# Moving the first slope table behind the x tiles, and converting 124 instead of 108 expert slices ahead of use

### What is the reference?

```python
h = rms_norm(x, g_mix)
proj = h @ w_in                       # 2048 -> 8448: q/k/v of both branches, two gates
y_a = swa_attention(qa, ka, va, sinks) @ w_up_swa    # window 128, 16 heads, ALiBi slopes
y_b = moba_attention(qb, kb, vb) @ w_up_moba         # blocks of 256, top 3 past blocks
x = x + (sigmoid(gate_a) * y_a + sigmoid(gate_b) * y_b) @ w_out
h = rms_norm(x, g_ffn)
x = x + hierarchical_moe(h, ...)      # 16 experts of width 512: top group of 4, top 2 in it
```

### What does the change do?

The slope table of head 0 (`table`) waited in the scheduler for nothing when it was placed; it now comes after the high half of the 13th x tile has been transposed (`hT_hi`, 13), and later tables lose the dependence on a score. NCONV goes from 108 to 124, and with it the list of converted slices, their eight groups and the mix in the ring (68 cast, 124 plain). The number issued in the attention stage stays at 80 items. Of the rest, 34 instead of 28 go into the gate stage (three instead of two in its odd rounds 3 to 13), and 18 instead of 8 come after it; each of these 18 waits for two more column blocks of the output projection than the one before, beginning at four.

```diff
-NCONV = 108
+NCONV = 124
...
             if c == 0:
-                step("ACT", "table", "table", 0.4, [("table_mult", 4 * (h - 1)), ("score", u - 2)], [("table", h + 1)], h=h)
+                step("ACT", "table", "table", 0.4, [("table_mult", 4 * (h - 1)), ("hT_hi", 13)], [("table", h + 1)], h=h)
...
         for c in range(2, 16):
             w.wait_ge(sem["gate_proj"], 8 * (c - 1))
             load_gate(e, c)
-            m = 2
+            m = 3 if c % 2 == 1 and c < 15 else 2
             while m > 0 and todo:
                 what, j = todo.pop(0)
                 m -= 1 if what == "e" else 2
                 convert(e, what, j)
-        for what, j in todo:
+        for i, (what, j) in enumerate(todo):
+            w.wait_ge(sem["wo_mm"], 4 + 2 * i)
             convert(e, what, j)
         w.wait_ge(sem["wo_mm"], 64)
```

### What did one profiled run look like?

How to read it: one execution, slowest core, us unless ns; L and a number is a source line. 1 busy time by engine, 2 the same in 40 slices (tenths; PEclk the granted TensorE clock), 3 DMA queues, 4 the chain that set the end, 5 groups by cost and what they waited for, 6 DMA issues and landing times.

```text
span 1734.1 us, 29735 instructions; the slowest of 8 cores (1715.3 to 1734.1 us)
## 1 busy us (share of the span) xinstructions
PE 1542.2 (89%) x11134; PEld 1015.4 (59%) x11134; DVE 770.8 (44%) x1219; ACT 675.9 (39%) x1149; POOL 148.6 (9%) x286
## 2 busy tenths in 40 slices
PE   0779999999999997999999996998779998988994
PEld 0555545866677665444444455887657676656761
DVE  0664677335333432211122121344446865774665
ACT  1564698687665667111111100333222323323221
POOL 1001111101000000011111200001000010000100
PEclk9989999999999998999999998999899999999998
DMA  8648877799999998577788898235499698897996
GB/s 197 199 131 121 122 110 121 99 125 126 114 118 129 110 108 180 110 124 130 129 127 128 130 113 278 77 119 110 90 232 238 172 220 218 206 236 164 229 236 229
DMA packets 56417, 266.95 MB, mean 154 GB/s; under 512 B 9424, under 2 KB 9680, under 8 KB 48144
## 3 DMA queue, kind: packets, MB, share of 16 engines
q0 software_dynamic: 27168, 152.06, 60.6%
q1 hardware_dynamic: 29104, 112.92, 19.5%
HBM read 408.61 MB, written 73.40 MB: 278 GB/s over the span
## 4 chain that ended last, share of the span: by engine, by line
PE 73%; DMA 10%; DVE 9%; issue 3%; ACT 2%; DVEq 0%; SPq 0%; ACTq 0%
PE psum L984 13%; PE psum L1113 13%; DMA arena<-wbf 7%; PE psum L1217 6%; PE psum L1119 6%; PE psum L996 6%; PE psum L1133 6%; PE psum L1230 4%; DVE arena L1767 4%; PE psum L1065 3%; PE psum L1093 3%; PE psum L1182 2%; DMA arena<-const_f 2%; PE psum L1153 2%; DMA arena<-wobf 2%
## 5 line engine op out<-in xcount | busy, mean ns | idle before, releaser
L984 PE MATMUL psum<-arena 128*128 128x512 bf16 x1072 | 256.2, 383 | 2.5 <-ACT arena L1340 2.0
L1217 PE MATMUL psum<-arena 128*128 128x224 bf16 x2048 | 218.6, 260 | 20.0 <-DMA arena<-wbf 16.2
L1217 PEld LDWEIGHTS psum<-arena 128*128 128x128 bf16 x2048 | 196.7, 98 | 52.2 <-issue 25.1
L1113 PE MATMUL psum<-arena 128*128 128x512 bf16 x1024 | 226.2, 379 | 0.0
L1359 ACT ACTIVATE arena<-psum 128x512 bf16<-128x512 f32 x320 | 166.5, 580 | 63.6 <-PE psum L1065 52.9
L1113 PEld LDWEIGHTS psum<-arena 128*128 128x128 bf16 x1024 | 100.2, 98 | 120.6
L984 PEld LDWEIGHTS psum<-arena 128*128 128x128 bf16 x1072 | 101.6, 98 | 110.2 <-issue 12.5
L1767 DVE TENSOR_TENSOR arena<-psum,arena 128x1024 f32<-128x1024 f32 x128 | 150.0, 1220 | 5.6 <-PE psum L1242 4.3
L1516 DVE SCALAR_TENSOR_TENSOR arena<-psum,arena 64x512 bf16<-64x512 f32 (+1 forms) x121 | 90.7, 749 | 136.1 <-ACT arena L1328 126.9
L1230 PE MATMUL psum<-arena 128*128 128x512 bf16 x512 | 118.7, 381 | 20.3 <-DVE arena L1749 6.4
L1443 ACT ACTIVATE arena<-psum,arena 64x512 bf16<-64x512 f32 x128 | 87.4, 683 | 122.3 <-PE psum L1230 121.5
(11 more groups left out here) (169 smaller groups left out, 1776.5 us busy)
## 6 DMA issues: line engine op xcount, KB each, us to landing
wbf<-wexp POOLq DMA_DIRECT2D x108, 512.0 KB, 11.6
arena<-wbf SPq DMA_DIRECT2D x108, 512.0 KB, 13.8
arena<-wexp POOLq DMA_DIRECT2D x84, 512.0 KB, 10.8
arena<-win POOLq DMA_DIRECT2D x58, 512.0 KB, 8.9
arena<-xs SPq DMA_DIRECT2D x24, 1024.0 KB, 8.1
arena<-wobf SPq DMA_DIRECT2D x18, 1024.0 KB, 6.0
wobf<-wo POOLq DMA_DIRECT2D x8, 1024.0 KB, 16.3
arena<-wup POOLq DMA_DIRECT2D x16, 512.0 KB, 13.4
```

The costliest lines, as they stand in the source:

```text
L984: r = e.matmul(PS(s["bank"], 0, s["width"]), lhsT=wslot[slot][:, k, :], rhs=rhs, start=(k == 0), stop=(k == 15))
L1113: r = e.matmul(PS(bank), lhsT=wt[:, k, :], rhs=hTo[:, k, tl:tl + 512], start=(k == 0), stop=(k == 15))
L1217: r = e.matmul(PS(bank, f * 256, f * 256 + 4 * CAP), lhsT=Wv[:, k, :], rhs=X[:, k, e4 * 4 * CAP:(e4 + 1) * 4 * CAP], start=(k == 0), stop= ...
```

### What were the times without the change?

| | before |
|---|---|
| time, median of 3 runs | 1731.55 us (1730.58 to 1732.45) |
| profiled execution: time, span of its slowest core | 1735.75 us, 1734.1 us |
| TensorE matmul busy | 1542.2 us (89%) |
| VectorE, ScalarE busy | 770.8 us, 675.9 us |
| chain that ended last: TensorE, DMA, VectorE | 73%, 10%, 9% |
| casting queue (q0) / SyncE's queue (q1), share of the 16 DMA engines' span | 60.6% / 19.5% |
| TensorE matmul busy in the attention stage, 100 to 700 us | 570.2 us |
| DMA share, 700 to 800 / 950 to 1000 us (gate stage) | 0.68 / 0.87 |
| issue to landing in the head: gmix_bc (issued at 1.51 us) / const_f (issued at 4.97 us) | 10.8 us / 30.2 us |
| conversions of expert slices / plain loads / cast loads | 108 / 108 / 84 |

### What happened to the run time?

Run time went up by 1.3%.

The kernel became slower: 1761.54 us as the median of six runs (1743.77 to 1768.59), a ratio of 1.0132 to the kernel before with an interval of 1.009 to 1.0174. The profiled execution took 1743.77 us, with a span of 1742.2 us. It is the shortest of the six: four of the others took 1759.9 to 1768.6 us, with one or two pairs of cores at a lower mean granted clock, which the experiments take up. The kernel before, run beside it, took 1747.83 and 1750.79 us in two more executions, which the ratio counts beside the three of the table. Executions over 1800 us, which the kernel before has as well (1819.22 us here), are in no ratio.

The account below looks back on a forecast made before the run. TensorE, busy 570 of 600 us in attention, was taken to carry the head's gain through. From 1731.5 us, minus 19 (head), minus 9 (experts), plus 3 (output projection) gave about 1705 us, range 1688 to 1721.

Parts of the forecast that it names:

- The forecast 3 us lost in the output projection: Output projection: the old 13.2 us wait for the third wo tile goes, new wo waits come; 3 us lost.
- The price of a conversion: Output projection: each conversion costs roughly 4.2 us of the DMA engines, 18 of them coming during the projection.
- The way to slower that was named: Output projection: 76 us of conversions hold wo loads up by 40 us over the first pass, giving 1744 us; slower 0.03.
- 19 us for the head: Head: ScalarE no longer idles for const_f, norms start earlier; 19 us of 23 gained, carrying through attention.
- 9 us for the experts: Expert stage: 16 slices become plain loads, about 27 us less transfer; 9 us gained of TensorE's 20.8 us waits.
- the 12.3 us at which gmix_bc: Head: gmix_bc, behind the first x tile, lands near 12.3 us, so norms can begin around then.
- The gate stage: hidden as forecast: Gate stage: six more conversions, 25 us of transfer at a DMA share of 0.68 to 0.87, stay hidden.

### Why was the prediction wrong?

**The main cause of the slower time is the 18 conversions in the output projection.** They lengthen the stretch from its first matmul to the first expert matmul from 216.2 to 254.3 us in the slowest core, by 38.1 us. With none of them there, and the gate stage's 34 kept, the stretch took 201.2 us and the kernel 1719.4 us instead of 1761.5; in executions without a lower clock in any pair of cores, 1700.5 and 1700.7 us instead of 1743.8 and 1748.0. With the slope table first again and all the conversions kept, TensorE still waited 50.8 us for wo, and the kernel took 1767.6 us against 1735.1 for the kernel before beside it.

- **The forecast 3 us lost in the output projection was the step that failed; it was 38.** The forecast was that the wait behind the eight old conversions goes and new waits on wo take its place, 3 us more in all. Its mechanism was right in both halves: the single 13.2 us wait for the third wo tile goes, and new waits come, because one conversion per two column blocks is more than the DMA engines have left. The size was guessed as if the two nearly cancelled. The price of a conversion was also near: 4.2 us forecast, 48.8% of 148 us over 18, or 4.0 us, measured. Left undone was the step from that price to the wait. Per wo tile (one of the eight column groups of `wo`), on which TensorE spends 7 us, the first pass over them admits two conversions, 8.0 us of all DMA engines, before the tile's own load and that of the x to be added back. Tiles took 31.8 us to land (6.8 with none of the 18), the waits came to 39.3 us, and during them the granted clock fell to 0.74 from 1050 to 1100 us, between TensorE's two levels on average; the wo matmuls' busy time rose from 120.7 to 131.2 us. Waits +26.1 and matmuls +10.5 make 36.6 of the 38.1 us.
- **The way to slower that was named, 40 us from held-up wo loads, is what happened**, and the 1744 us worked out for it is near the 1743.8 us of the profiled execution. So close a figure is luck: 19 us for the head was 4 too many, 9 us for the experts 6 too few, and that execution is the shortest of six. The way had been given a chance of 0.03, although its terms were the forecast's own numbers. (The forecast's own terms add up to 1706.5 us, written as about 1705.)
- **The head: 19 us forecast, 15 measured.** The slope table no longer holds ScalarE until const_f, its constants, lands. The first norm of an x tile moved from 35.55 to 8.38 us, earlier than the 12.3 us at which gmix_bc, the norm's weights, was to release it (it waited for its x tile alone), and the start of the gates from 693.2 to 678.3. The fourth x tile arrived only at 31.67 us, and TensorE's waits in the head fell by 13.8 us; the credit was 4 us too large. With the table moved alone, executions without a clock loss took 1714.7 to 1716.8 us where the kernel before took 1731.
- **The experts: 9 us forecast, 15.1 measured.** With 16 more slices loaded plain, TensorE's waits for slices fell from 20.8 to 3.3 us; assuming that bursts would stay limited by transfers was too cautious.
- **The gate stage: hidden as forecast.** With six more conversions it took 333.6 us before and after, with the DMA share at 1.00 from 800 to 900 us.
- **A term was missing: the clock in attention.** In some executions one to three pairs of neighbouring cores have a low mean clock. Where a trace shows it, such a core runs at a granted clock of about 0.81 from about 110 to 260 us. With the table moved alone, these executions took 1731.5 to 1736.6 us and the others 1714.7 to 1716.8, so that such an execution gives back the head's gain. The changed kernel takes 1743.8 and 1748.0 us without such a pair, 12 to 16 us above the kernel before, and 1759.9 to 1768.6 us in the other four of its six executions, which make up the rest of the measured 1.3%. Such a pair shows in 21 of 31 executions with the table moved and in 5 of 20 of the kernel before in the same runs. That the earlier head brings it is likely but not shown: with the table first again and the conversions kept, none of five had it, but on a chip where none of nine of the kernel before had it either, and where the moved table was not measured.

Why do loads of 1 MB that TensorE needs at once fare so badly beside conversions that the experts read only among their last 26 of 192 slices? With all 18 issued at once, GpSimd's queue, which carried them and the last weights of the gate stage, held 84.7% of the engines' time from 968 to 1093 us and SyncE's loads 12.7%. In the changed kernel a packet of the converting queue holds an engine for 0.551 x 120 x 16 / 493 = 2.1 us, one of SyncE's for 0.387 x 120 x 16 / 3789 = 0.2 us, both on average. Taking turns by packet gives the conversions the larger share, and the trace shows the turns: with all 18 at once, from 1042 to 1076 us, while the router's weights in their short rows were on the way, each queue moved 225 packets, for 96.4% and 0.8% of the engines' time. In the changed kernel it was 64 packets each from 1033 to 1045 us, for 73.3% and 16.4%. The Trainium skill, page "DMA: Bandwidth & Descriptors", section "Queues, rings and completion order", says that each engine goes round its queues packet by packet. By that rule the urgent load has no precedence, and these equal counts agree. That conversions in shorter packets would do less harm was not tried.

A conversion also buys less than it costs here. Against the kernel with none in the projection (201.2 us there, 488.0 us in the experts), 18 of them gave the experts 12.0 us as changed (0.7 us each), 8.9 us when issued after the first pass over `wo` and 11.7 us all at once. They cost the projection 53.1 us as changed (about 3 us each), 27.6 us after the first pass (1.5 each) and 69.8 us all at once (3.9 each). None of the three places pays.

### What carries over to other kernels?

Work moved into a stage for its idle DMA time has to fit between that stage's own loads: compare the price of one piece with the time between two loads that the compute engine waits for, tile by tile, and not with the stage's mean DMA share. Where two queues share the DMA engines, compare also how long a packet of each holds an engine. Gate-stage loads had a whole round of slack and lost nothing at a share of 1.00; the wo loads had two tiles of slack and lost 39 us. When the strongest way to slower is made of terms that the forecast itself uses, work it out before giving it a chance.

### What did the runs show that was not expected?

The granted clock fell in two neighbouring cores at once (2 and 3, 6 and 7 in the profiled execution with only the table moved) to 0.81 for some 150 us of attention, with TensorE busy 45 to 50 of each 50 us, while other cores of the same die stayed near 1.00. That is neither of TensorE's two levels: the mean of the 128x512 projection matmuls from 120 to 260 us was 436 ns on such a core and 380 ns on another. The Trainium skill, page "TensorE: Matmul & The Clock Gate", section "Seeing it yourself", names a third state of 13/16, 81.2%, that takes the whole die. The level agrees with 0.81; the extent does not, as cores 0 and 1 stayed at 0.97 to 1.00 from 100 to 250 us while 2 and 3 of their die were at 0.81 to 0.84. What makes it more frequent stays open: before it fell, from 50 to 100 us, TensorE had been busy 35 of 50 us on cores of either kind. Later, from 700 to 1000 us in the gates, TensorE was busy in all eight cores of the changed kernel (297 us or more of 300) at a granted clock of 1.00.
